# Order of the second layer's projection tiles, and the place of the first layer's early exponential, in a two-layer hybrid trunk

### Which function is being tuned?

```python
for layer in range(2):
    h = rms_norm(x, g) * (1 + scale) + shift
    if layer == 0:
        hy_u, hy_g, q, k, v, df_g = split(h @ w_in)
        y_a = long_conv_branch(hy_u) * silu(hy_g)
        o = diff_attention(q, k, v, lam)           # softmax
        y_b = rms_norm(o, subln_g) * (1 - lam_init) * silu(df_g)
        out = concat([y_a, y_b]) @ w_out
    else:
        q, k, v, g = split(h @ w_in)               # 1024, 256, 256, 1024 columns
        q, k = rms_norm(q, q_g), rms_norm(k, k_g)  # per head of 128
        o = gqa_attention(q, k, v)                 # 8 query heads, 2 of keys and values
        out = (o * silu(g)) @ w_out
    x = x + gate * out
# outputs: rms_norm(x) and, for prompts, the keys and values of both layers
```

### Which lines change?

The second layer's list for prompts becomes queries, gates, keys and values, where it was queries, keys and values, gates; the weight blocks are loaded in the order to match. The folds of P's second layer stand at places 33, 37, 41 and 45 of that list, where they stood at places 33, 35, 37 and 39. The exponential that has its table loaded ahead of attention stands directly behind the last Silu in the prompts' first layer, where it stood behind the last copy; prompts no longer have it in the second layer. Latents are as they were.

```diff
@@ a_groups
                 if l == 1 and g != "S":
                     k, v = [[x for x in out if x[0] == part] for part in "kv"]
                     kv = k[:4] + [x for pair in zip(v, k[4:]) for x in pair] + v[4:]
-                    at = out.index(("k", 0, 0, False))
-                    out[at:at + 16] = kv
+                    q, gates = [[x for x in out if x[0] == part] for part in "qg"]
+                    out = q + gates + kv
                 return out
@@ gpsimd_program, weight blocks
-                                col = (0, 1, 2, 6, 3, 4, 7, 5)[blk] if l == 0 else blk
+                                col = ((0, 1, 2, 6, 3, 4, 7, 5), (0, 1, 2, 3, 6, 7, 8, 9, 4, 5))[l][blk]
@@ scalar_program, proj
                             ac.activation(a.sgT[:, cc, tb * 512:(tb + 1) * 512], ps, AF.Silu).then_inc(
                                 *done("proj_act", key))
+                            if g != "S" and l == 0 and (blk, n) == (1, 3):
+                                ac.activation(first_exp[:], epsc[:], AF.Exp).then_inc(*done("proj_act"))
...
                     late.flush()
+                    if g == "S":
+                        ac.activation(first_exp[:], epsc[:], AF.Exp).then_inc(*done("proj_act"))
                     marks.note(((g, l, "proj"), "act"), "proj_act")
-                    ac.activation(first_exp[:], epsc[:], AF.Exp).then_inc(*done("proj_act"))
@@ vector_program, proj
-                        if (part == "g" and n % 2 == 1 if l == 1 else at in (31, 33, 35, 37)) and folds:
+                        if at in ((33, 37, 41, 45) if l else (31, 33, 35, 37)) and folds:
                             fold_gate(g, l, *folds.pop(0))
```

### What did one profiled run look like?

The page is one execution under the profiler, slowest core; times in us unless marked ns, Lnnn a source line. Parts: engine busy times, 40 slices in busy tenths (PEclk is TensorE's granted clock), DMA queues, the critical chain, the costliest instruction groups (busy, mean ns, idle before and its releaser), DMA issues.

```text
span 802.5 us, 14617 instructions; the slowest of 8 cores (743.2 to 802.5 us)
## 1 busy us (share of the span) xinstructions
PE 693.4 (86%) x4852; PEld 400.5 (50%) x4852; DVE 481.8 (60%) x926; ACT 440.1 (55%) x932; POOL 113.0 (14%) x108
## 2 busy tenths in 40 slices
PE   2289999997969988999998879889898999898993
PEld 0144444465746654444576656535644554563551
DVE  4844767773458857749853388743543673461585
ACT  2525686522366755554523568469545548854552
POOL 0200100110033400100100224201004510000000
PEclk9999999999978999999999969999999999999998
DMA  7994853568570005715757430039533004375022
GB/s 231 183 177 134 194 94 54 85 112 159 132 145 2 2 4 105 129 26 80 130 104 162 113 73 1 1 56 182 138 77 53 1 2 82 74 194 180 1 107 108
DMA packets 36059, 77.98 MB, mean 97 GB/s; under 512 B 3753, under 2 KB 21835, under 8 KB 35212
## 3 DMA queue, kind: packets, MB, share of 16 engines
q0 software_dynamic: 15936, 45.88, 34.2%
q1 hardware_dynamic: 20044, 31.10, 11.3%
HBM read 101.87 MB, written 20.97 MB: 153 GB/s over the span
## 4 chain that ended last, share of the span: by engine, by line
PE 55%; DVE 16%; ACT 12%; DMA 7%; issue 7%; DVEq 0%; SPq 0%; ACTq 0%; POOLq 0%
PE pball L1010 12%; PE pball L1235 12%; PE pball L878 11%; PE pball L1101 6%; DVE sb_region L2273 4%; DMA ndk<-sb_ring 4%; PE pball L1191 3%; ACT sb_region L1830 3%; ACT sb_region L1833 2%; DVE sb_region L2276 2%; PE pball L710 2%; PE pball L1133 2%; ACT sb_region L1867 2%; DMA sb_hT<-ev_w_out 1%; PE pball L1142 1%
## 5 line engine op out<-in xcount | busy, mean ns | idle before, releaser
L1911 ACT ACTIVATE sb_region<-pball 128x1024 bf16<-128x1024 f32 x64 | 63.5, 1016 | 35.2 <-PE pball L1133 35.0
L1010 PE MATMUL pball<-sb_region,sb_wbuf 128*128 128x512 bf16 x320 | 73.6, 379 | 2.8 <-DMA sb_wbuf<-ev_w_in 2.8
L1010 PE MATMUL pball<-sb_hT,sb_wbuf 128*128 128x512 bf16 x320 | 74.5, 382 | 1.4 <-DVE sb_gate_bc L2616 1.4
L1901 ACT COPY sb_ring<-pball 128x256 f32<-128x256 f32 x80 | 29.3, 373 | 57.5 <-DMA ndk<-sb_ring 18.4
L2186 DVE SCALAR_TENSOR_TENSOR sb_region<-sb_region,sb_vA 128x1024 f32<-128x1024 f32 x24 | 30.8, 1285 | 34.7 <-ACT sb_region L1761 34.7
L1235 PE MATMUL pball<-sb_wide,sb_ybuf 128*128 128x256 bf16 (+1 forms) x256 | 49.2, 338 | 1.2 <-DVE sb_ybuf L2594 0.9
L1191 PE MATMUL pball<-sb_region 128*128 128x130 bf16 x512 | 40.5, 239 | 10.9 <-DVE sb_ring L2563 10.2
L1010 PEld LDWEIGHTS pball<-sb_region,sb_wbuf 128*128 128x128 bf16 x320 | 30.4, 98 | 36.8 <-issue 3.0
L1010 PEld LDWEIGHTS pball<-sb_hT,sb_wbuf 128*128 128x128 bf16 x320 | 30.5, 98 | 36.1 <-issue 2.8
L2273 DVE TENSOR_TENSOR sb_region<-sb_region,sb_spec 128x1024 bf16<-128x1024 bf16 x64 | 40.0, 686 | 12.5 <-ACT sb_region L1810 10.4
L1705 ACT ACTIVATE sb_ring<-sb_x 128x1024 bf16<-128x1024 f32 (+1 forms) x32 | 33.1, 1036 | 24.0 <-DVE sb_x L2633 18.8
(11 more groups left out here) (214 smaller groups left out, 1483.6 us busy)
## 6 DMA issues: line engine op xcount, KB each, us to landing
sb_wbuf<-ev_w_in POOLq DMA_DIRECT2D x20, 512.0 KB, 7.0
sb_x<-xp SPq DMA_DIRECT2D x16, 512.0 KB, 5.3
y_p<-sb_x SPq DMA_DIRECT2D x16, 512.0 KB, 3.4
sb_wbuf<-od_w_in POOLq DMA_DIRECT2D x14, 512.0 KB, 6.0
sb_ring<-ev_w_in POOLq DMA_DIRECT2D x12, 512.0 KB, 7.2
sb_x<-w_mod_first POOLq DMA_DIRECT2D x4, 1024.0 KB, 22.0
sb_modw<-w_mod_late POOLq DMA_DIRECT2D x8, 512.0 KB, 5.8
sb_ring<-w_mod_late POOLq DMA_DIRECT2D x8, 512.0 KB, 6.3
```

What stands on the lines that cost most here:

```text
L1010: mm = te.matmul(pb[b], wb[:, kc, c2 * 128:(c2 + 1) * 128], HT(*a.tag)[:, kc, tb * 512:(tb + 1) * 512], start=(kc == 0), stop=(kc == 7))
L1911: ac.activation(E[i % 8], pball[:, b * 512:(b + 2) * 512], AF.Exp, scale=a.scale).then_inc(*done("att_act", (a.tag, "E", i)))
```

### What were the times without the change?

| what | before |
|---|---|
| time, median of 3 runs | 804.74 us (803.97 to 806.03) |
| profiled execution | 804.15 us, span 802.5 us (core 7) |
| spans of odd cores | 796.0, 797.7, 801.0, 802.5 us |
| spans of even cores | 754.1, 758.6, 749.7, 743.2 us |
| busy share on core 7 | TensorE 86%, VectorE 60%, ScalarE 55% |
| chain that ended last | TensorE 55%, VectorE 16%, ScalarE 12%, DMA 7% |
| attention's exponentials begin, second layer | P at 606.18 us, Q at 741.17 us |

### What happened to the run time?

The kernel now needs 0.74% more time.

The changed kernel took 810.3 us (median of 9 runs, 806.25 us the lowest) against 803.97 us for the kernel before; the ratio is 1.0074, with a 95% interval of 1.0051 to 1.0097. It is slower. Runs in the chip's slower state, two of these nine among them, are left out of every ratio here and of the medians of the experiments.

A forecast was written before the change was run, and what follows sets the result against it. The prediction took TensorE as the bound, ScalarE and VectorE close behind, odd cores ending last. Q -5.0, P +2.5 and first layer -1.6 summed to -4.1 us, so 800.6 us, range 797.5 to 804.0.

The forecast's parts named there:

- P's loss through the folds: P's second layer: four folds moved into keys and values keep VectorE about 24 us until scores may start; 2.5 us lost.
- the 21.7 us of before: P's second layer in the old order, until scores may start: 19.65 us plus 2 us for the table load.
- the bubbles: Second layer's keys and values straight behind the queries: TensorE waits of 4.9 us (P) and 5.3 us (Q), expected to go.
- Q's gain: Q's second layer: gate tiles in between remove bubbles, -5.3 us, taken as -5.0 since four staging tiles wait for stores.
- The first layer's exponential: First layer, table load moved ahead of the last two copies: 0.8 us less for each group, -1.6 us in all.
- The table loads at the queries' end: Second layer, between queries and gates: two more loads at 1.28 us, should be absorbed.
- The prediction's strongest way to the other side: Folds, slow stores and extra table loads delay P's attention 10 us, Q gains only 3; 810 us. Chance of slower: 0.07.

### Why was the prediction wrong?

The prediction was 4.1 us faster; the kernel became some 6 us slower (ratio 1.0074), and 6.8 us when it ran again beside the kernel before (809.66 against 802.87 us). The main cause is the four folds of the gate into P's output weights, moved from the gate tiles, where VectorE idles, into the keys and values that attention now waits for. With only these four put back among the gate tiles, the stretch from P's first query matmul to its first exponential fell from 88.6 to 82.7 us, and the kernel from 809.66 to 803.29 us. The order itself, without the folds, is no loss in these two stretches: P's is 82.7 us against 84.4 us, Q's 78.5 us against 80.6 us.

Step by step:

- **P's loss through the folds, forecast as 2.5 us.** The mechanism was right, the size too small: P's stretch grew by 4.2 us on most odd cores (84.4 to 88.6 us). The prediction had the scores start 24 us after the first key matmul, 21 us of VectorE's work and 3 us for the first key's table load and norm. VectorE began its first norm 4.2 us after that matmul and then ran for 20.4 us without a gap, and the scores started after 24.8 us. The first exponential came 0.7 us behind the scores on the cores at full clock and 1.1 us on core 7, at a granted clock of 0.50 (1.2 GHz). That last term was in the 21.7 us of before but left out of the 24 us. TensorE did not set this start: on core 7 its clock was 0.50 from 595 to 598 us, on cores 3 and 5 it was 1.00 up to the scores, and on all four odd cores they started 24.8 us after the first key matmul. The gate tiles with the last two sums of squares took 28.3 us, some 0.5 us more than the bare tiles; the prediction had counted these sums, which stood among the keys and values before, as part of the bubbles.
- **Q's gain, forecast as 5.0 us.** It was 2.0 us (80.6 to 78.6 us, means of the odd cores). The step that failed is that the bubbles go. They shrank: the keys and values took 17.6 us of TensorE (723.52 to 741.12 us) instead of 20.1 us, where 14.8 us were forecast, and 0.5 us of that gain went to the sums of squares, now behind the first gate tiles. ScalarE no longer has a backlog from the queries, but four keys in a row cost it 1.2 us each, where a tile of matmuls with its share of the transposes takes TensorE 0.93 us (14.8 us for 16), behind a table load of 1.28 us at 725.35 us. VectorE did the norms of all four at that pace before it copied the first transposed key out of its PSUM bank at 731.86 us, and TensorE waited 1.44 us for this copy, since a further transpose needed the bank. At the end the scores waited 1.58 us for the last cast. For P, with the folds put back among the gates, the same wait was 1.37 us, behind a copy that had waited 0.79 us for a key's store out of one of the four staging tiles.
- **The first layer's exponential, forecast as 1.6 us.** It was 0.4 us by the traces. TensorE's second scores came 4.80 us after the start of the last key and value matmuls instead of 5.00 us, for each group. The step that failed is that ScalarE's load sets the start: attention's exponentials also wait for VectorE's last cast, the load delayed the copies ahead of that cast, and ScalarE idled 0.73 us. With only this part of the change the kernel took 803.02 us against 802.87 us.
- **The table loads at the queries' end, forecast as absorbed.** They were. Between 559.96 and 565.88 us ScalarE loaded three tables, and TensorE was busy 28.19 of the 28.26 us between 556.30 and 584.56 us.
- **A cost that the prediction had not at all.** In every kernel with the new order of the second layer the time exceeded the longest core's span by 3.5 to 4.4 us, in every other by 1.3 to 2.1 us. That is 2.2 us, and it cancels what the order gains: with the folds among the gates the longest span was 799.2 us, 2.0 us under before, and the time 803.29 us against 802.87 us. It stayed with the exponential of the second layer put back (3.5 to 4.3 us) and did not come with that exponential left out of the kernel before (1.4 to 1.6 us), so it goes with the order; by what way is open.

The sum is not closed, but its gap can be placed. From P's first query matmul to the end of the span, the whole second layer, the odd cores took 280.1 to 281.0 us before and with the first layer's part alone, and 283.2 to 283.9 us in both traces of the changed kernel: 2.8 us more, of which P's stretch gives 4.2 and Q's -2.0 us. With -0.4 us for the first layer and 2.2 us beyond the spans that makes 4.6 of the 6.8 us measured on that chip. The other 2.2 us lie ahead of the second layer. P's second layer began between 515.0 and 524.6 us on the odd cores of all traces, kernel before included, on average at 518.7 us before, at 517.0 us with the first layer's part alone and at 520.4 us in the changed kernel. The cores of one kernel differ by more than this (515.9 to 521.7 us before), so whether it is scatter or an effect of the change isn't shown. Against the forecast of -4.1 us the misses are 3.0 us for Q, 1.7 us for P, 1.2 us for the first layer, 2.2 us beyond the spans, 0.6 us in the rest of the second layer and these 2.2 us.

The prediction's strongest way to the other side ended at 810 us, with P's attention held up by 10 us and Q gaining 3 us. The kernel took 810.3 us, but P's stretch grew by 4.2 us only; that the number agrees is chance.

The Trainium skill, "ScalarE: Activation LUTs", section "What ACT_TABLE_LOAD costs", gives about 1283 ns for a load of any set, and about 1380 ns more of drain at every switch. The trace agrees on the first, 1.28 us in all of them. It does not show the second: an exponential of the queries' norm ended at 559.94 us, the load ran from 559.96 us, and Silu began at 561.25 us, so a switch cost ScalarE 1.3 us here. Where a page and the trace differ the trace decides; an estimate from the page's 2.66 us a switch would put the three at that place at 8.0 us, where they took 3.9 us.

### What carries over to other kernels?

Work that rides in an engine's idle time has to move along when the stages around it are reordered. Sum each engine's work for the stage that will stand last ahead of the next dependence, own work and riders, and set it against the bounding engine: here 11.7 us of VectorE's own work went beside 15 us of matmul with the scores 18.9 us after the first key matmul, and with some 8.9 us of folds they came after 24.8 us. Taking a backlog away from one place also shows the next limit behind it, so a bubble's whole length is an upper bound of the gain. And an early table load helps only up to the next event that the same start waits for.

### What did the runs show of the hardware?

- An `ACT_TABLE_LOAD` that no early exponential had brought forward stood behind the wait of its activation: it began with the arrival of the scores, after 0.82 us in which ScalarE was idle, and the first exponential came 1.96 us behind the scores' start instead of 1.28 us.
- The time of the whole program and the longest core's span differ by an amount that depends on the kernel: 1.3 to 2.1 us for three kernels, 3.5 to 4.4 us for the kernels with the other order, with no overlap in some 100 runs. A span alone doesn't rank such kernels.
- ScalarE's squares of a key need no load behind Silu: the two squares ran from 724.65 us in the table that Silu had left, and only the logarithm behind them had one loaded, at 725.35 us.
